# The sliding branch between the units of V, the other branch in four banks, low parts on VectorE alone

## The chip, the cores and the metric

The kernel runs on the 8 cores of one Trainium2 chip. Each core computes 128 of the 1024 tokens of the output; keys and values it computes for all tokens itself, so the cores exchange nothing. The time is that of the slowest core, in microseconds of the device.

## The reference

One decoder layer for x of 1024 x 2048 (h is the normalised and conditioned x):

```python
proj = h @ w_in                      # fq fk fv flog sq sk sv g_fox g_swa m_fox m_swa
o_fox = forgetting_attention(fq, fk, fv, flog)        # 8 heads of 128, causal, decay by cumsum(log_sigmoid(flog))
o_swa = sliding_window_attention(sq, sk, sv, sinks)   # 16 query heads of 64, window 128
y_fox = (o_fox * silu(g_fox)) @ w_br_fox
y_swa = (o_swa * silu(g_swa)) @ w_br_swa
merged = sigmoid(m_fox) * y_fox + sigmoid(m_swa) * y_swa
z = alpha * x + gate * (merged @ w_out)
out = layer_norm(z) * ln_g + ln_b
```

All products are of float32 quality. The kernel gets it by splitting each operand into a high part in fp32r (a rounded float32) and a low part, the rest, and adding three products: high by high, high by low, low by high.

## The kernel before

The weights come as **pieces** of 128 x 512 float32. A table, `ALL`, names 516 pieces in the order in which TensorE uses them, and behind each the tasks that follow it. Two neighbours are one DMA (a pair, 512 KB), issued by SyncE into a ring of raw buffers: 3 at first, 4 more once the first piece of the last head's V has been used, 6 more after its second. For each piece ScalarE makes the high part (L629), then VectorE the low part (L915), then TensorE multiplies. Every engine walks the same table. Three pieces are split ahead of TensorE; from the position `TAIL` on this grows to eight, with five more buffers for parts.

What stands in the table, in order: the units of K and V of heads 1 to 7, four pieces each (kinds `K`, `V`; 24 products of 128 x 128 by 128 x 512 each, L1283), and between them the `own` pieces, which multiply only the core's 128 tokens (queries, gates, `m0` to `m7` for the two merge gates). The attention of head h stands among the pieces of head h+1 (`v_turn`, `scores`, `p_turn`, `p_v`). At the end stand the last head's V, four pieces in a row; 32 pieces `ys` of the sliding branch, with the last head's attention among them; 32 pieces `yf` of the other branch; 64 pieces `out`. `ys` and `yf` are four column blocks n of eight pieces c each. One block is a sum in one PSUM bank; `y_out` on VectorE multiplies it by its merge gate (L1197), and for `yf` adds both (L1199, L1201). `m_turn` transposes the merged block and splits it for the `out` pieces (L1206).

From `TAIL` on the low part of every third piece is made by GpSimd (`POOL_LO`, L603) and not by VectorE. The merge gates were stored to DRAM (`stage`) and are fetched by ScalarE's DMA queue (`fetch`, L787) when h's space has come free; x, gate, ln_g and ln_b are loaded likewise (`end_load`). `tasks_of` puts some tasks of ScalarE and VectorE a few positions later than TensorE's.

Tensors in the rows: `w_raw` and `late_f` hold raw pieces, `w_hi`, `w_lo` and `late_r` their parts; `units`, `own_bank`, `score_banks` and `turn_bank` are PSUM; `own_bank` is W0, `turn_bank` T, `score_banks` SB, `units` U in the code.

Of the kernel before, what the change touches and what calls it, by code (L numbers as in the profile page):

```python
# [63 lines left out]
OWN_JOBS = ["fq0", "fq1", "sq0", "sk", "sv", "gs0", "gf0", "gf1", "sq1", "gs1"] + [f"m{n}" for n in range(8)]  # L64
# [8 lines left out]
             ((19, 20), (21,), (22,)), ((23,), (24,), (25,), (26,), (27, 28, 29)))  # L73


def make_schedule():
# [24 lines left out]
    for n, (unit, width) in enumerate(zip(units, groups)):  # L101
# [33 lines left out]
LATE_TASKS = {("ys", 0, 4): [("v_turn", 7, 0)], ("ys", 1, 0): [("v_turn", 7, 1)], ("ys", 1, 3): [("scores", 7)],  # L135
              ("ys", 2, 3): [("p_turn", 7)], ("ys", 2, 7): [("p_v", 7)], ("ys", 3, 2): [("end_load", "lng")],
              ("ys", 3, 4): [("fox_turn", 2)], ("ys", 3, 6): [("end_load", "lnb")], ("yf", 0, 3): [("end_load", "x")]}
END = [((kind, n, c), LATE_TASKS.get((kind, n, c), []) + ([("m_turn", n - 1)] if kind == "yf" and n and c == 7 else [])
        + ([("y_out" if kind == "ys" else "yf_out", n + 4 * (kind == "yf"))] if c == 7 else []))
       for kind in ("ys", "yf") for n in range(4) for c in range(8)]  # L140
END += [(("out", n, c), [("m_turn", 3)] if (n, c) == (0, 7) else [("z_out", n)] if c == KD - 1 else [])
# [1513 lines left out]
```

## Time and profile before

| | |
|---|---|
| median of 3 runs | 922.06 us (920.47 to 923.85) |
| the profiled execution | 922.18 us |
| its span, slowest core (core 1) | 920.6 us (all cores 910.7 to 920.6) |
| TensorE busy | 845.5 us (92%) |
| VectorE busy | 552.6 us (60%), 803 instructions |
| ScalarE busy | 428.2 us (47%) |
| GpSimd busy | 72.5 us (8%), 71 instructions |
| DMA | 195.58 MB, mean 212 GB/s |

All times of the rows are microseconds from the start of the span of core 1, the slowest. Busy shares over the whole span mix the opening, the long middle and the end; the rows are taken from the end, from the start of the last head's V at about 762 us on.

```profile
PE   3889999988999999999999899999999999898883
...
DVE  3546665356553346676566556765665453688996
...
POOL 1000000000000000000000000000000000355651
...
DMA  7999976325445346776666476857576456999971
```

These four lines of the page cut the span into 40 slices of 23 us, with the busy share in tenths. In the last seven VectorE, GpSimd and the DMA engines are busier than in the middle, and TensorE is less so.

### The profile page before, as it was taken

The numbers are of one execution on the slowest core, as the hardware profiler recorded it, in microseconds if no ns is written. First come the engines' busy times: TensorE is split into PE (matmuls) and PEld (weight loads), VectorE is DVE, ScalarE is ACT, GpSimd is POOL, SyncE is SP. The second block draws the span as 40 slices with busy tenths as digits, with TensorE's granted clock in tenths as the row PEclk, the third lists the DMA queues.
The fourth block names the chain that finished last, engine by engine and source line by source line (L and its number), as shares of the span: only waits on it lengthen the run. The fifth ranks groups of instructions, "written<-read, shape, count | busy, mean of one in ns | idle before, by whom it ended". The sixth has DMA issues, their size and how long they took to land.

```text
span 920.6 us, 14254 instructions; the slowest of 8 cores (910.7 to 920.6 us)
## 1 busy us (share of the span) xinstructions
PE 845.5 (92%) x4332; PEld 652.7 (71%) x4332; DVE 552.6 (60%) x803; ACT 428.2 (47%) x722; POOL 72.5 (8%) x71
## 2 busy tenths in 40 slices
PE   3889999988999999999999899999999999898883
PEld 1366666666778887777787687878787888686662
DVE  3546665356553346676566556765665453688996
ACT  2522322243553345545445445555545553567761
POOL 1000000000000000000000000000000000355651
PEclk9989999989999999999999999999999999999997
DMA  7999976325445346776666476857576456999971
GB/s 219 334 332 334 305 239 207 117 94 180 138 137 162 106 156 191 234 204 206 194 219 217 154 213 215 244 181 229 181 238 203 150 162 218 323 318 317 338 243 46
DMA packets 52202, 195.58 MB, mean 212 GB/s; under 512 B 6160, under 2 KB 8856, under 8 KB 49824
## 3 DMA queue, kind: packets, MB, share of 16 engines
q1 hardware_dynamic: 44096, 181.52, 62.5%
q10 hardware_dynamic: 8032, 13.15, 4.3%
q8 instruction: 37, 0.61, 0.3%
q14 instruction: 37, 0.30, 0.1%
HBM read 188.88 MB, written 5.77 MB: 211 GB/s over the span
## 4 chain that ended last, share of the span: by engine, by line
PE 70%; DVE 10%; DMA 9%; issue 5%; ACT 4%; SPq 1%; DVEq 0%; ACTq 0%
PE units L1283 31%; PE own_bank L1272 6%; PE own_bank L1274 5%; PE own_bank L1273 5%; DMA w_raw<-w_main 5%; DVE w_lo L915 3%; PE turn_bank L1297 3%; DMA x_raw<-x_turned 3%; PE units L1272 2%; PE units L1274 2%; PE units L1273 2%; ACT w_hi L629 2%; DMA ada_ring<-w_ada_tiles 1%; PE score_banks L1267 1%; PE own_bank L1283 1%
## 5 line engine op out<-in xcount | busy, mean ns | idle before, releaser
L915 DVE TENSOR_TENSOR w_lo<-w_raw,w_hi 128x512 fp32r<-128x512 f32 x333 | 223.3, 695 | 186.6 <-ACT w_hi L629 185.5
L629 ACT CAST w_hi<-w_raw 128x512 fp32r<-128x512 f32 x335 | 199.0, 621 | 212.1 <-PE units L1283 101.0
L1283 PE MATMUL units<-h_hi,w_hi 128*128 128x512 f32 x480 | 157.2, 409 | 4.7 <-DVE w_lo L915 2.7
L1283 PE MATMUL units<-h_lo,w_hi 128*128 128x512 f32 x480 | 152.5, 399 | 0.0
L1283 PE MATMUL units<-h_hi,w_lo 128*128 128x512 f32 x480 | 152.1, 398 | 0.0
L1272 PE MATMUL own_bank<-w_hi,h_hi 128*128 128x512 f32 (+1 forms) x288 | 115.9, 402 | 19.0 <-DVE w_lo L915 17.6
L1273 PE MATMUL own_bank<-w_lo,h_hi 128*128 128x512 f32 (+1 forms) x288 | 111.4, 387 | 0.0
L1274 PE MATMUL own_bank<-w_hi,h_lo 128*128 128x512 f32 (+1 forms) x288 | 111.3, 387 | 0.0
L1283 PEld LDWEIGHTS units<-h_lo,w_hi 128*128 128x128 f32 x480 | 91.4, 190 | 22.3
L1283 PEld LDWEIGHTS units<-h_hi,w_lo 128*128 128x128 f32 x480 | 91.0, 190 | 22.3
L1283 PEld LDWEIGHTS units<-h_hi,w_hi 128*128 128x128 f32 x480 | 87.6, 191 | 23.9 <-issue 6.2
L1272 PEld LDWEIGHTS own_bank<-w_hi,h_hi 128*128 128x128 f32 x288 | 54.6, 190 | 42.6 <-issue 32.2
L1274 PEld LDWEIGHTS own_bank<-w_hi,h_lo 128*128 128x128 f32 x288 | 54.9, 191 | 12.0
L1273 PEld LDWEIGHTS own_bank<-w_lo,h_hi 128*128 128x128 f32 x288 | 54.9, 190 | 10.5 <-issue 1.0
L1115 DVE SCALAR_TENSOR_TENSOR gate_acc<-w_raw,c_sb,gate_acc 128x512 f32<-128x512 f32 x60 | 45.0, 750 | 23.8 <-DMA w_raw<-w_main 20.5
L672 ACT ACTIVATE h_hi<-work,mod 128x1024 fp32r<-128x1024 f32 x16 | 18.4, 1152 | 52.5 <-DVE work L969 52.5
L603 POOL TENSOR_TENSOR late_r<-late_f,late_r 128x512 fp32r<-128x512 f32 x21 | 31.4, 1498 | 138.6 <-ACT late_r L629 138.6
L609 POOL MEMSET v_hi<- 128x512 f32 x4 | 2.1, 528 | 493.5 <-PE turn_bank L1274 493.5
L629 ACT CAST late_r<-late_f 128x512 fp32r<-128x512 f32 x53 | 30.5, 620 | 16.1 <-PE units L1274 12.8
L915 DVE TENSOR_TENSOR w_lo<-late_f,w_hi 128x512 fp32r<-128x512 f32 x35 | 34.1, 1004 | 5.9 <-ACT w_hi L629 5.3
L915 DVE TENSOR_TENSOR late_r<-late_f,late_r 128x512 fp32r<-128x512 f32 x32 | 31.7, 1023 | 7.7 <-ACT late_r L629 7.4
L1272 PE MATMUL units<-late_r 128*128 128x512 f32 x62 | 26.2, 422 | 6.9 <-DVE late_r L915 5.8
(279 smaller groups left out, 1202.7 us busy)
## 6 DMA issues: line engine op xcount, KB each, us to landing
w_raw<-w_main SPq DMA_DIRECT2D x208, 512.0 KB, 4.6
late_f<-w_main SPq DMA_DIRECT2D x50, 512.0 KB, 14.1
ada_ring<-w_ada_tiles SPq DMA_DIRECT2D x11, 2048.0 KB, 16.9
ada_more<-w_ada_tiles SPq DMA_DIRECT2D x5, 2048.0 KB, 17.5
x_raw<-x_turned SPq DMA_DIRECT2D x8, 1024.0 KB, 17.5
staged<-staging ACTq DMA_DIRECT2D x18, 256.0 KB, 2.4
w_raw<-w_start SPq DMA_DIRECT2D x8, 384.0 KB, 19.1
late_f<-staged ACTq DMA_DIRECT2D x12, 256.0 KB, 14.0
```

Source lines behind the costliest of these rows:

```text
L603: nc.gpsimd.tensor_tensor(slot_lo[w_slot(w)], raw, slot_hi[w_slot(w)].bitcast(F32), ALU.subtract).then_inc(S["pool_lo"], 1)
L609: nc.gpsimd.memset(kz_hi.bitcast(F32), 0.0)
L629: nc.scalar.copy(slot_hi[w_slot(w)], raw).then_inc(S["piece_hi"], 1)
L672: nc.scalar.activation(h_hi[:, k, :], work[:, k % 2, :], ACT.Identity, bias=mod[:, 0, k:k + 1]).then_inc(S["h_hi_ready"], 1)
L915: tt(slot_lo[w_slot(w)], raw, slot_hi[w_slot(w)].bitcast(F32), ALU.subtract).then_inc(S["piece_lo"], 1)
L1115: ins = stt(out=gate_acc[:], in0=raw, scalar=c_sb[:, r:r + 1], in1=gate_acc[:], op0=ALU.mult, op1=ALU.add)
L1267: return nc.tensor.transpose(dst, src, ident[:])
L1272: mm(dst, s_hi, m_hi_, start=start, stop=False, skip_group_check=True)
L1273: mm(dst, s_hi, m_lo_, start=False, stop=False, skip_group_check=True)
L1274: return mm(dst, s_lo, m_hi_, start=False, stop=stop, skip_group_check=True)
L1283: last = mm(banks[a], w, h[:, k, halves[a]], start=(k == 0 and part == 0), stop=(stop and part == 2))
L1297: last = mm(T[g:g + 32, 0:2 * P], c_sb[:, r:r + 1].broadcast_to([P, 32]), ada_tile(k)[:, r, :], start=(r < 4), stop=(r >= KD - 4), skip_gr ...
```

## The change

The `ys` pieces move: eight stand behind each of the last head's four pieces of V. The sliding result is turned ahead of them, behind the last head's K, into the two score banks, and its parts lie where the probabilities' parts lay. All four sums of `ys` use W0 one after the other; the four sums of `yf` have a bank each, and `YF_ORDER` puts their last pieces near the end of the 32 (the first seven pieces of blocks 0, 1 and 2, four of block 3, then the rest in turn). The last head's attention stands among the last `ys` and the `yf` pieces. The merge gates of the sliding branch (`m4` to `m7`) are computed ahead of the others and fetched one by one into the space of the sliding branch's raw inputs. GpSimd makes no low parts. ln_g and ln_b are loaded among the `out` pieces.

```diff
-OWN_JOBS = ["fq0", "fq1", "sq0", "sk", "sv", "gs0", "gf0", "gf1", "sq1", "gs1"] + [f"m{n}" for n in range(8)]
+OWN_JOBS = ["fq0", "fq1", "sq0", "sk", "sv", "gs0", "gf0", "gf1", "sq1", "gs1"] + [f"m{n}" for n in (4, 5, 6, 7, 0, 1, 2, 3)]
...
+V_TASKS = {(0, 3): [("fox_turn", 0)], (0, 6): [("fox_turn", 1)], (0, 7): [("y_out", 0)], (1, 1): [("m_load", 2)],
+           (1, 3): [("end_load", "m")], (1, 7): [("y_out", 1)], (2, 1): [("m_load", 3)], (2, 3): [("end_load", "gate")],
+           (2, 7): [("y_out", 2)], (3, 3): [("v_turn", 7, 0)], (3, 6): [("v_turn", 7, 1)], (3, 7): [("y_out", 3)]}
...
+            if c == 3 and head == 7:
+                late = late + [("swa_turn", 0), ("swa_turn", 1)]
+            if c == 1 and head == 7:
+                early = early + [("m_load", 0), ("m_load", 1)]
...
+    for c in range(4):
+        put(("V", FOX_HEADS - 1, c), *{0: [("og_f",)], 3: [("v_out", 7)]}.get(c, []))
+        for i in range(8):
+            put(("ys", c, i), *V_TASKS.get((c, i), []))
...
+YF_ORDER = [(n, c) for n in range(3) for c in range(7)] + [(3, c) for c in range(4)]
+YF_ORDER += [(0, 7), (3, 4), (1, 7), (3, 5), (2, 7), (3, 6), (3, 7)]
+LATE_TASKS = {("yf", 0, 1): [("scores", 7)], ("yf", 0, 5): [("end_load", "x")], ("yf", 1, 1): [("p_turn", 7)],
+              ("yf", 1, 6): [("p_v", 7)], ("yf", 2, 3): [("fox_turn", 2)], ("yf", 3, 6): [("m_turn", 0)],
+              ("out", 0, 1): [("m_turn", 1)], ("out", 0, 4): [("m_turn", 2)], ("out", 0, 7): [("m_turn", 3)],
+              ("out", 1, 8): [("end_load", "lng")], ("out", 1, 12): [("end_load", "lnb")]}
...
-TAIL = len(SCHEDULE) - 1
+TAIL = POSITION["V", FOX_HEADS - 1, 2] + 1
...
-TAIL_PAIR, END_PAIR = len(SCHEDULE) // 2 + 1, len(SCHEDULE) // 2 + 5
+TAIL_PAIR, END_PAIR = [POSITION["V", FOX_HEADS - 1, c] // 2 + 4 * (c + 1) for c in range(2)]
...
-POOL_LO = [w for w in range(TAIL_W, len(W_ITEMS)) if w % 3 == 0]
...
-        y_banks = (U[:, 0, :], U[:, 1, :], W0[:])
+        y_banks = (W0[:],) * 4 + (U[:, 0, :], U[:, 1, :], W0[:], U[:, 2, :])
...
-        out_banks = (U[:, 2, :], U[:, 3, :], U[:, 0, :], U[:, 1, :])
+        out_banks = (U[:, 3, :], U[:, 0, :], U[:, 1, :], U[:, 2, :])
...
-                for w in POOL_LO:
-                    pool_split(w)
...
+                def m_load(n):
+                    if n >= 2:
+                        act.wait_ge(S["y_read"], n - 1)
...
+                    fetch(m_gate[n], ("own_out", f"m{n + 4}"), m_loaded[n])
...
                 def y_chunk(kind, n, c):
...
-                        if b >= 3:
-                            pe.wait_ge(S["y_read"], b - 2)
-                        elif b == 0:
+                        if b == 0:
+                            own_read_wait(pe, OWN_JOBS[-1])
+                            pe.wait_ge(S["og_s_low"], 2)
+                        elif b < 4:
+                            pe.wait_ge(S["y_read"], b)
```

TensorE around the last head's second piece of V. Before, transposes of both branches' results stand between pieces of V and nothing else (L1283: products of V; L1267: transposes):

```order
L1283 MATMUL units<-h_hi,w_lo 128x512 x2
L1267 MATMUL score_banks<-ident,o_fox 128x128 x3
L1267 MATMUL turn_bank<-ident,o_swa 128x128 x4
L1283 MATMUL units<-h_hi,w_hi 128x512 x2
L1283 MATMUL units<-h_lo,w_hi 128x512 x2
L1283 MATMUL units<-h_hi,w_lo 128x512 x2
```

Now the end of the first eight sliding pieces stands there (L1277 to L1279: the three products of one piece with `pt_hi` and `pt_lo`, now the sliding result's parts; L1272: transposes; L1288: products of V):

```order
L1279 MATMUL own_bank<-w_hi,pt_lo 128x512
L1272 MATMUL score_banks<-ident,o_fox 128x128 x3
L1277 MATMUL own_bank<-w_hi,pt_hi 128x512
L1278 MATMUL own_bank<-w_lo,pt_hi 128x512
L1279 MATMUL own_bank<-w_hi,pt_lo 128x512
L1288 MATMUL units<-h_hi,w_hi 128x512 x2
```

A sliding piece now stands directly ahead of V's next piece, and the transposes of the sliding result have gone to an earlier place.

ScalarE from the last head's exponential on. Before (L629: high parts; L736, L738: table load and exponential; L746: copies of the turned probabilities):

```order
L736 ACTIVATE var<-std 128x8
L738 ACTIVATE scratch,row_sum<-score_banks,neg_max 128x1024 [waits max_ready]
L629 CAST late_r<-w_raw 128x512 [waits raw_loaded_2,piece_used] x2
L629 CAST late_r<-w_raw 128x512 [waits raw_loaded_0,piece_used]
L629 CAST w_hi<-w_raw 128x512 [waits raw_loaded_0,piece_used]
L629 CAST w_hi<-w_raw 128x512 [waits raw_loaded_1,piece_used]
L746 CAST pt_hi<-score_banks 128x512 [waits p_turned,pv_done]
```

Now (L622, L729, L731, L741 are these; L820 the loads of x):

```order
L729 ACTIVATE var<-std 128x8
L731 ACTIVATE scratch,row_sum<-score_banks,neg_max 128x1024 [waits max_ready]
L622 CAST w_hi<-late_f 128x512 [waits raw_loaded_3,piece_used]
L820 DMA o_swa<-x_own 128x512 [waits swa_turned,q_turned]
L820 DMA o_swa<-x_own 128x512
L820 DMA q_nat<-x_own 128x512 x2
L622 CAST late_r<-late_f 128x512 [waits raw_loaded_3,piece_used]
L622 CAST late_r<-late_f 128x512 [waits raw_loaded_7,piece_used] x2
L741 CAST pt_hi<-score_banks 128x512 [waits p_turned,pv_done,piece_used]
```

The four loads of x stand between the exponential and the copies, with a high part ahead of them and three behind.

VectorE at the end of the other branch. Before (L1199, L1201: one sum of both branches; L915: low parts; L1206: the low part of a turned merged block):

```order
L1199 TENSOR_TENSOR staging<-units,late_f 128x512 [waits piece_used,m_loaded_4,staged_out_0,staged_out_1]
L1201 TENSOR_TENSOR late_f<-late_f,staging 128x512 [waits y_read]
L915 TENSOR_TENSOR late_r<-late_f,late_r 128x512 [waits merged_ready,piece_hi]
L915 TENSOR_TENSOR late_r<-w_raw,late_r 128x512 [waits piece_hi] x2
L915 TENSOR_TENSOR w_lo<-w_raw,w_hi 128x512 [waits piece_hi] x2
L1206 TENSOR_TENSOR late_r<-score_banks,late_r 128x512 [waits m_hi_ready]
L1199 TENSOR_TENSOR staging<-own_bank,late_f 128x512 [waits piece_used,m_loaded_5]
L1201 TENSOR_TENSOR late_f<-late_f,staging 128x512 [waits y_read]
```

Now (L1204, L1206: the sums; L921: low parts; L1211: the turned block):

```order
L1204 TENSOR_TENSOR staging<-units,late_f 128x512 [waits piece_used,m_loaded_4,staged_out_0,staged_out_1]
L1206 TENSOR_TENSOR late_f<-late_f,staging 128x512 [waits y_read]
L921 TENSOR_TENSOR late_r<-w_raw,late_r 128x512 [waits merged_ready,piece_hi]
L921 TENSOR_TENSOR late_r<-w_raw,late_r 128x512 [waits piece_hi]
L1204 TENSOR_TENSOR staging<-units,late_f 128x512 [waits piece_used,m_loaded_5]
L1206 TENSOR_TENSOR late_f<-late_f,staging 128x512 [waits y_read]
L921 TENSOR_TENSOR late_r<-w_raw,late_r 128x512 [waits merged_ready,piece_hi]
L921 TENSOR_TENSOR w_lo<-w_raw,w_hi 128x512 [waits piece_hi]
L1204 TENSOR_TENSOR staging<-own_bank,late_f 128x512 [waits piece_used,m_loaded_6]
L1206 TENSOR_TENSOR late_f<-late_f,staging 128x512 [waits y_read]
L921 TENSOR_TENSOR w_lo<-w_raw,w_hi 128x512 [waits merged_ready,piece_hi]
L1211 TENSOR_TENSOR late_r<-score_banks,late_r 128x512 [waits m_hi_ready]
```

Before, five low parts stood between the first sum and the first turned block, and no second sum. Now two more sums stand there, with two low parts behind the first, two behind the second and one behind the third.

## Rows read from the trace of the kernel before

**Rows 1.** The table of stages, core 1: length, busy time of each engine (instructions), granted clock, DMA

```profile
762.00:786.00 24.00, 24.00 (x113) 19.58 (x112) 7.78 (x12) 7.09 (x12) 1.29 (x1) 1.00 0.72 222
...
786.00:906.00 120.00, 103.69 (x451) 80.71 (x451) 102.76 (x117) 79.58 (x141) 61.91 (x41) 0.97 0.87 287
```

**Rows 2.** Waits of TensorE from 762 to 906 us: total, times, longest

```profile
PE units L1272 <- DVE late_r L915: 5.8, 4, 3.4
...
PE turn_bank L1267 <- DVE v_lo L1063: 2.7, 1, 2.7
PE own_bank L1272 <- DVE late_r L915: 2.3, 1, 2.3
...
PE turn_bank L1272 <- DVE pt_lo L1080: 0.5, 1, 0.5
```

**Rows 3.** Groups by shape, 786 to 906 us: busy us, mean ns, idle before

```profile
L915 DVE TENSOR_TENSOR w_lo<-late_f,w_hi 128x512 fp32r<-128x512 f32 x35 | 34.1, 1004 | 5.9 <-ACT w_hi L629 5.3 <-DVE late_f L1201 0.2 <-DVE z_stats L1216 0.2
L915 DVE TENSOR_TENSOR late_r<-late_f,late_r 128x512 fp32r<-128x512 f32 x31 | 31.0, 1033 | 5.9 <-ACT late_r L629 5.6 <-DVE late_f L1201 0.2 <-DVE z_stats L1216 0.2
L603 POOL TENSOR_TENSOR late_r<-late_f,late_r 128x512 fp32r<-128x512 f32 x20 | 30.1, 1509 | 26.5 <-ACT late_r L629 26.5
```

**Rows 4.** Timeline of GpSimd: start, us, instruction, idle before it

```profile
848.08 3.44 POOL L603 TENSOR_TENSOR late_r<-late_f,late_r 128x512 fp32r<-128x512 f32 x2 [0.24 <-ACT late_r L629]
...
891.41 1.29 POOL L603 TENSOR_TENSOR late_r<-late_f,late_r 128x512 fp32r<-128x512 f32 x1 [5.45 <-ACT late_r L629]
```

**Rows 5.** Timeline of VectorE, low parts

```profile
850.30 2.98 DVE L915 TENSOR_TENSOR late_r<-late_f,late_r 128x512 fp32r<-128x512 f32 x3
...
887.03 1.88 DVE L915 TENSOR_TENSOR w_lo<-late_f,w_hi 128x512 fp32r<-128x512 f32 x3
```

**Rows 6.** The table of stages in steps of 4 us

```profile
764.00:768.00 4.00, 4.00 (x19) 3.23 (x18) 3.08 (x4) 0.86 (x3) 0.00 (x0) 1.00 0.18 66
...
796.00:800.00 4.00, 2.48 (x9) 2.18 (x10) 3.85 (x6) 1.57 (x4) 1.90 (x2) 0.73 1.03 335
800.00:804.00 4.00, 4.00 (x17) 3.19 (x16) 2.71 (x4) 1.98 (x4) 1.29 (x1) 0.85 1.02 340
...
884.00:888.00 4.00, 1.24 (x3) 1.08 (x4) 3.83 (x5) 0.56 (x2) 1.26 (x1) 0.82 1.00 320
888.00:892.00 4.00, 4.00 (x14) 3.14 (x14) 2.81 (x5) 2.48 (x4) 0.59 (x1) 0.75 0.68 260
```

**Rows 7.** Timeline of TensorE: first two pieces, last product

```profile
786.04 0.39 PE L1272 MATMUL units<-w_hi,late_r 128*128 128x512 f32 x1
...
786.74 0.40 PE L1272 MATMUL units<-w_hi,late_r 128*128 128x512 f32 x1
...
906.05 0.40 PE L1274 MATMUL units<-w_hi,late_r 128*128 128x512 f32 x1
```

**Rows 8.** The chain of waits: one piece of V

```profile
774.24 5.60 PE units L1283 x24
```

**Rows 9.** Timeline of ScalarE: fetches, table load, exponential

```profile
780.83 2.15 ACTq L787 DMA_DIRECT2D late_f<-staged  x4
783.12 1.14 ACT L629 CAST late_r<-late_f 128x512 fp32r<-128x512 f32 x2 [1.84 <-issue]
...
805.34 1.28 ACT L736 ACT_TABLE_LOAD   x1
...
806.75 1.10 ACT L738 ACTIVATE scratch<-score_banks,neg_max 128x1024 f32<-128x1024 f32 x1
```

**Rows 10.** Timeline of VectorE: maximum, one sum of both branches

```profile
804.02 1.23 DVE L1071 TENSOR_REDUCE neg_max<-score_banks 128x1 f32<-128x1024 f32 x1 [1.30 <-PE score_banks L1274]
...
847.19 0.68 DVE L1199 TENSOR_TENSOR staging<-units,late_f 128x512 f32<-128x512 f32 x1
...
848.84 1.53 DVE L915 TENSOR_TENSOR w_lo<-late_f,w_hi 128x512 fp32r<-128x512 f32 x1 [0.17 <-DVE late_f L1201]
```

**Rows 11.** Pairs asked for from 766 to 772 us: time to landing

```profile
DMA to landing us min/median/max: 3.5/4.9/6.4
```

More of the change, by code:

```diff
@@ L126, in make_schedule @@
     assert not left
-    for c, tasks in enumerate(([("og_f",)], [("fox_turn", 0), ("swa_turn", 0)],
-                               [("fox_turn", 1), ("swa_turn", 1), ("end_load", "m")], [("v_out", 7), ("end_load", "last m")])):
-        put(("V", FOX_HEADS - 1, c), *tasks)
+    for c in range(4):
+        put(("V", FOX_HEADS - 1, c), *{0: [("og_f",)], 3: [("v_out", 7)]}.get(c, []))
+        for i in range(8):
+            put(("ys", c, i), *V_TASKS.get((c, i), []))
     return rows
 SCHEDULE = make_schedule()
[L135 to L141, printed above, removed]
+YF_ORDER = [(n, c) for n in range(3) for c in range(7)] + [(3, c) for c in range(4)]
[4 more added lines that the diff above has]
+              ("out", 1, 8): [("end_load", "lng")], ("out", 1, 12): [("end_load", "lnb")]}
+END = [(("yf", n, c), LATE_TASKS.get(("yf", n, c), []) + ([("yf_out", 4 + n)] if c == 7 else [])) for n, c in YF_ORDER]
+END += [(("out", n, c), LATE_TASKS.get(("out", n, c), []) + ([("z_out", n)] if c == KD - 1 else []))
         for n in range(4) for c in range(KD)]
@@ L173 @@
     _ring = _ring[1:] + _ring[:1]
-POOL_LO = [w for w in range(TAIL_W, len(W_ITEMS)) if w % 3 == 0]
-LO_NUMBER = {}
-for _w in range(len(W_ITEMS)):
-    LO_NUMBER[_w] = (_w in POOL_LO, sum((v in POOL_LO) == (_w in POOL_LO) for v in range(_w + 1)))
 LATER_MID = {"scalar": {"s_scores": 1}, "vector": {}}
@@ L806, in end_load @@
                 def end_load(part):
                     if part == "lng":
-                        act.wait_ge(S["pv_done"], FOX_HEADS)
-                        act.dma_start(lng[:], ln_g.broadcast_to([P, D])).then_inc(L["lng"], 16)
+                        product_wait(act, "V", FOX_HEADS - 1)
+                        act.dma_start(lng, ln_g.broadcast_to([P, D])).then_inc(L["lng"], 16)
                     elif part == "lnb":
-                        act.wait_ge(S["fox_turned"], 3)
-                        act.dma_start(lnb[:], ln_b.broadcast_to([P, D])).then_inc(L["lnb"], 16)
-                    elif part in ("m", "last m"):
-                        last_v_wait(act, 1 if part == "m" else 2)
-                        for n in (range(4) if part == "m" else range(4, 8)):
-                            fetch(m_gate[n], ("own_out", f"m{(n + 4) % 8}"), m_loaded[n])
+                        act.dma_start(lnb, ln_b.broadcast_to([P, D])).then_inc(L["lnb"], 16)
+                    elif part == "m":
+                        last_v_wait(act, 1)
+                        for n in range(4, 8):
+                            fetch(m_gate[n], ("own_out", f"m{n - 4}"), m_loaded[n])
+                    elif part == "gate":
+                        last_v_wait(act, 2)
+                        for n in range(4):
+                            fetch(gate_b[n], ("gate_out", n), L["gate"])
```

103 lines of the change are left out of this document (53 added, 50 removed).

## The prediction

> **What bounds the kernel now.** I read the table of stages first [rows 1]. From 762 to 786 us TensorE is busy all the time, VectorE 7.8 of 24 us. From 786 to 906 us TensorE is busy 103.7 of 120 us and VectorE 102.8: time is lost with the last 128 pieces, the products of both branches and of the output. Of TensorE's 16.3 us without work the waits [rows 2] name the largest, and VectorE ends each of them, mostly with the low part of a piece.
>
> Why VectorE is that busy shows in its rows by shape [rows 3]: a low part takes 1.0 us on average here. The timeline takes this mean apart. Where GpSimd sits idle (886.0 to 891.4 us, [rows 4]) three low parts take 1.88 us, 0.69 for the first and 0.60 for each behind it [rows 5]. Beside two low parts of GpSimd's own (848.1 to 851.5 us, [rows 4]) three take 2.98 us. One of GpSimd's thus costs VectorE up to 1.1 us and relieves it of 0.60. In the Trainium skill the page "SBUF — State Buffer", Who interferes with whom, gives the cause: a tensor_tensor of VectorE with both inputs in SBUF contends with GpSimd's reads for one port, and whichever comes second stands still until the first has ended. By that rule, the trace agrees. Another page, "Perfetto Trace Analysis", Optimizing Scalar/DVE Operations, speaks for leaving work on GpSimd where VectorE is full, with the doubt that between these two it may not help; if it did help here, taking 41 low parts back would cost VectorE 41 x 0.60 = 25 us where the rows give 8 us won.
>
> The queues are the second limit. Their share goes from 0.18 (764 to 768 us) to about 1.0 and falls between 888 and 892 us [rows 6]. TensorE ends at 906.45 us [rows 7], 16 us later, with some 22 pieces in buffers. So transfers don't bind the end, but a kernel that uses pieces much faster meets them.
>
> Behind TensorE's last product stands a chain on VectorE and the store: 920.6 - 906.45 = 14.2 us. The change leaves it alone: ln_g and ln_b are asked for some 40 pieces ahead of the end (28 us), 1 MB each.
>
> **The change part by part.**
>
> 1. TensorE's work is moved, none is added. A piece takes 0.70 us (786.04 to 786.74, [rows 7]), a piece of V 5.60 us [rows 8]. From the start of the last head's V, at about 762.0, to 906.45 us are 144.5 us. Of these 16.3 are waits. Two stretches stand at a lower mean granted clock, 0.73 and 0.85 over 8 us and 0.82 and 0.75 over another 8 [rows 6], between the levels of 1.2 and 2.4 GHz: 4 us x (0.27 + 0.15 + 0.18 + 0.25) = 3.4 us lost. What is left, 124.8 us, is work and hand-overs that both kernels have.
>
> 2. All low parts on VectorE: 124 in place of 83 in this stretch, as 41 are GpSimd's [rows 1]. The two largest groups of VectorE's are 66 in 65.1 us [rows 3], so 83 take some 82 us. 124 x 0.60 = 74 us: 8 us of VectorE won, and the pieces of 1.8 us that TensorE waited behind are gone. GpSimd did nothing else here.
>
> 3. The sliding pieces between the pieces of V: a block of nine is 5.6 + 8 x 0.70 = 11.2 us of TensorE against 9 x 0.60 = 5.4 us of low parts, where before VectorE had room up to 786 and none behind. With part 2 this takes away the 16.3 us of waits and the 3.4 us of clock. What is late next I looked for by following each engine's list with the durations of the rows.
>
> 4. Four fetches behind sliding piece (1, 3) stand on ScalarE, where three pieces are split ahead. They block it: four took 2.15 us, and its next instruction came 1.84 us late [rows 9]. Three pieces last 2.1 us; a high part of 0.62, a low part of 0.69 and an estimated 0.2 of hand-overs leave 0.6 to spare, so TensorE loses 2.15 - 0.6 = 1.5 us. Two more fetches stand in the K stage beside copies of V: by the same count up to 1.1 us, nothing if the copies come early. I take 0.6.
>
> 5. The two turns of V's last head stand 3 pieces apart in place of 4, each with a high part, a low part and a place in two lists: TensorE waits 0.6 us for the second and 1.0 us for the scores. Before, one wait of 2.7 us stood here [rows 2].
>
> 6. From the scores to the last product with V. ScalarE has in a row: its wait for the maximum over the scores (1.23 us, [rows 10]), table load and exponential (805.34 to 808.0 us, 2.7 us, [rows 9]), a high part, the four fetches of x (2.6 us, an estimate between the 2.15 above and a little more behind full queues), three high parts, and only then two copies of the turned probabilities: 1.3 + 2.7 + 0.55 + 2.6 + 1.65 + 1.05 = 9.9 us. VectorE's copies stand behind one more high and low part: 12.5 us. TensorE gets there after twelve pieces and a turn, 9.2 us: 3.3 us of wait (bounds 0.5, as before [rows 2], and 4).
>
> 7. The end of the other branch. The last pieces of its four sums stand two apart, and each sum costs VectorE 1.65 us (847.19 to 848.84, [rows 10]). Between the end of the first sum's products and the low part of the first turned block stand three sums and five low parts: 3 x 1.65 + 5 x 0.60 + 0.60 = 8.6 us. TensorE needs that block after six pieces and a turn, 4.6 us: a wait of 4.1 us, and 0.9 us for the second block, behind the fourth sum. I take 5.0 (bounds 2, if sums and low parts overlap better, and 6). Before, these hand-overs were spread, with 2.3 us as the longest on this bank [rows 2].
>
> 8. Clock: behind the two waits of 3 to 4 us it may fall as it did behind the one of 3.4 us [rows 2, 6], which cost 1.7. I take 2.1 us for both together (0 to 3.4).
>
> 9. A new wait: the four sliding sums share one bank, so each waits until VectorE has read the last. A piece of V, 5.6 us, stands between and hides it.
>
> The transfers: the first pair for the new buffers is asked for when V's first piece has been used, as before. It is needed after seven pieces and two turns, 5.6 us; the first of four such pairs landed after 3.5 us [rows 11], and 1.5 us of high and low part follow. From then on the queues are full, and by 816 us as many bytes are in as before. TensorE stands there some ten pieces behind what has landed. I cost it at nothing.
>
> Sum: 124.8 + 0.6 + 1.5 + 1.6 + 3.3 + 5.0 + 2.1 = 138.9 against 144.5 us, that is -5.6. The profiled execution took 922.18 us (span 920.6), the median of the runs is 922.06. So 916.5 us.
>
> **The rivals.**
>
> A. Nearly all that was lost is won. Waits 6 and 7 come out at their lower bounds and the clock holds: 124.8 + 0.6 + 1.5 + 1.6 + 0.5 + 2 = 131.0, or -13.5: 908.6 us. For it speaks that VectorE has 8 us more room; against it that its list has the sums in a row.
>
> B. The queues bind. They are full from 768 us in both kernels, with the same bytes but for two fetches moved ahead (0.5 MB, 1.6 us at the 335 GB/s of [rows 6]), and they start 0.7 us later for a turn. If TensorE's end stays 16 us behind theirs, the gain is 1 us: 921 us. For it: a share of 1.0 over 120 us. Against it: the pieces that lie ready when they end.
>
> C. Slower: three ahead is too few for eight sliding pieces in a row. Each hand-over in the stretch of V would pass on to TensorE: two copies on ScalarE (1.1 us), seven fetches (3.9), two low parts on VectorE (1.3), 6.3 us, of which 2 are in my sum; and the clock falls behind three of them, 4.8 us. 916.5 + 4.3 + 4.8 = 925.6 us. It decides where a high part starts over 0.6 us after its buffer came free. Against it: up to 786 us TensorE is busy 24 of 24 us with the same three ahead [rows 1], though with fewer such pieces in a row.
>
> D. The slow low parts come from full queues and not from GpSimd, and stay at 1.0 us. From 808 us on VectorE has 88 of them and 20 us of other work (102.8 - 82.5): it ends at 916.5 us, 10 later than TensorE now: 932 us. Against it: the three in 1.88 us stand where the share is 1.00 [rows 5, 6].
>
> **How the numbers follow.** The forecast has 0.51, A 0.17, B 0.14, C 0.15, D 0.03. Faster by over 0.3% (2.8 us, what runs of this kernel can tell, so below 919.3 us): A and nearly all of the forecast, 0.65. Within 0.3%: B and the rest of the forecast, 0.17. Slower: C and D, 0.18. The forecast's own range is 911 to 920 us. The one that holds 8 of 10 reaches to A and leaves out D and most of C: 908 to 923 us.
>
> **What would show it.** Low parts of 0.7 us at most through the end: part 2 against D. From 762 to 808 us no wait of TensorE over 1 us but at the four fetches: part 4 against C. Some 3 us ahead of the last product with V, released by VectorE's copy of the probabilities: part 6. Some 4 us ahead of the first output piece, released by the low part of the turned block: part 7. The transfers' end near 890 us, TensorE's some 10 us behind it: the forecast against B. I am wrong if TensorE waits for transfers while it works on the other branch, or if the stretch of V ends later than 812 us.

## The result and the profile after

| | before | after |
|---|---|---|
| median | 921.07 us (919.59 to 936.54, 9 runs) | 917.12 us (912.17 to 934.19, 9 runs) |
| on a second chip | 920.95 us (11 runs) | 912.76 us (911.06 to 916.43, 6 runs) |

The ratio of after to before is 0.9932 with an interval of 0.991 to 0.9955: 6 us faster, 4 to 8 by the interval. On the second chip it is 0.9912 (0.9887 to 0.9936). In some executions, whatever the kernel, the cores of one die (cores 0 to 3 or 4 to 7) run at a lowered clock: the ratios leave these executions out (the medians without them are 921.0 and 915.0 us), and such dies are left out of what is compared below. After is therefore read at core 1 (span 910.0 us; the other cores of its die 902.3 to 913.2), before at core 1 too, as in the rows (920.6 us).

The stages of core 1 in the trace of after (length, busy time of each engine with its instructions, granted clock, DMA share, GB/s), to be held against [rows 1]:

```profile
762.00:786.00 24.00, 22.42 (x101) 17.78 (x100) 16.34 (x27) 12.10 (x22) 0.00 (x0) 1.00 0.78 248
...
810.00:834.00 24.00, 21.66 (x103) 17.64 (x103) 17.14 (x30) 15.13 (x29) 0.00 (x0) 0.93 0.98 300
834.00:858.00 24.00, 19.35 (x84) 15.22 (x83) 21.44 (x35) 14.31 (x26) 0.00 (x0) 0.93 1.00 331
...
sum 134.00, PE 123.49 PEld 98.66 DVE 104.80 ACT 83.99 POOL 0.00; mean PE 20.58 PEld 16.44 DVE 17.47 ACT 14.00 POOL 0.00
```

GpSimd (POOL) is idle; VectorE's work now begins with V's first piece (16.3 of 24 us up to 786, before 7.8) and is 104.8 us from 762 us on, before 7.8 + 102.8 = 110.5. TensorE's worst stage is 834 to 858 us.

Its waits on core 1, 755 to 900 us (total, times, longest), the answer to [rows 2]:

```profile
PE units L1277 <- DVE late_r L1211: 4.7, 1, 4.7
PE own_bank L1277 <- DVE w_lo L921: 1.6, 1, 1.6
PE turn_bank L1277 <- DVE pt_lo L1086: 1.4, 1, 1.4
PE units L1277 <- DVE late_r L921: 1.2, 2, 0.9
PE score_banks L1482 <- DVE q_lo L1073: 0.9, 1, 0.9
PE turn_bank L1272 <- DVE v_lo L1069: 0.7, 1, 0.7
```

That is 10.5 us in place of 16.3, and nearly half of it is one wait: for the low part of the first turned block. VectorE's largest group by shape, low parts, 786 to 896 us, the answer to [rows 3]:

```profile
L921 DVE TENSOR_TENSOR late_r<-late_f,late_r 128x512 fp32r<-128x512 f32 x45 | 28.9, 685 | 11.3 <-ACT late_r L622 11.3
```

They take 0.685 us each where before they took 1.00 to 1.03. The stretch from the turns of the sliding result to the last product went from 144.5 to 137.3 us: TensorE starts it at 759.07 us, and its last product is

```profile
895.93 0.39 PE L1279 MATMUL units<-late_r 128*128 128x512 f32 x1
```

### The profile page after: what moved, and what is told of

Its sections match the earlier page's. It is cut to its first block, busy times and chain, and to the rows that moved or that the text cites. A ratio compares the mean times of both kernels' runs of the same rounds, so it can differ in the third digit from the quotient of the medians.

```text
span 932.2 us, 14269 instructions; the slowest of 8 cores (902.3 to 932.2 us)
## 1 busy us (share of the span) xinstructions
PE 865.5 (93%) x4332; PEld 670.0 (72%) x4332; DVE 547.8 (59%) x845; ACT 429.2 (46%) x722; POOL 9.3 (1%) x29
## 4 chain that ended last, share of the span: by engine, by line
PE 70%; DMA 9%; DVE 9%; issue 6%; ACT 4%; SPq 1%; DVEq 0%; ACTq 0%
PE units L1288 30%; PE own_bank L1277 6%; DMA w_raw<-w_main 6%; PE own_bank L1279 6%; PE own_bank L1278 6%; PE turn_bank L1302 4%; DVE w_lo L921 3%; DMA x_raw<-x_turned 3%; ACT w_hi L622 2%; PE own_bank L1288 2%; PE units L1277 1%; PE score_banks L1272 1%; PE units L1278 1%; PE units L1279 1%; PE score_banks L1288 1%
## 5 line engine op out<-in xcount | busy, mean ns | idle before, releaser
L921 DVE TENSOR_TENSOR w_lo<-w_raw,w_hi 128x512 fp32r<-128x512 f32 x341 | 226.2, 688 | 193.0 <-ACT w_hi L622 191.3
L622 ACT CAST w_hi<-w_raw 128x512 fp32r<-128x512 f32 x341 | 202.4, 620 | 223.3 <-PE units L1288 112.3
L1288 PE MATMUL units<-h_hi,w_hi 128*128 128x512 f32 x480 | 159.7, 415 | 5.8 <-DVE w_lo L921 2.8
L1288 PE MATMUL units<-h_lo,w_hi 128*128 128x512 f32 x480 | 155.5, 406 | 0.0
L1288 PE MATMUL units<-h_hi,w_lo 128*128 128x512 f32 x480 | 155.4, 406 | 0.0
L1277 PE MATMUL own_bank<-w_hi,h_hi 128*128 128x512 f32 (+1 forms) x288 | 115.6, 401 | 16.5 <-DVE w_lo L921 15.2
L1279 PE MATMUL own_bank<-w_hi,h_lo 128*128 128x512 f32 (+1 forms) x288 | 111.2, 386 | 0.0
L1288 PEld LDWEIGHTS units<-h_hi,w_lo 128*128 128x128 f32 x480 | 94.0, 196 | 22.4
L1288 PEld LDWEIGHTS units<-h_lo,w_hi 128*128 128x128 f32 x480 | 93.6, 195 | 22.2
L1288 PEld LDWEIGHTS units<-h_hi,w_hi 128*128 128x128 f32 x480 | 90.3, 197 | 24.8 <-issue 6.7
L1277 PEld LDWEIGHTS own_bank<-w_hi,h_hi 128*128 128x128 f32 x288 | 54.6, 190 | 39.9 <-issue 29.5
L1279 PEld LDWEIGHTS own_bank<-w_hi,h_lo 128*128 128x128 f32 x288 | 54.8, 190 | 11.7
L1278 PEld LDWEIGHTS own_bank<-w_lo,h_hi 128*128 128x128 f32 x288 | 54.9, 191 | 10.5 <-issue 1.0
L921 DVE TENSOR_TENSOR w_lo<-late_f,w_hi 128x512 fp32r<-128x512 f32 x49 | 31.5, 685 | 9.8 <-ACT w_hi L622 9.3
L921 DVE TENSOR_TENSOR late_r<-late_f,late_r 128x512 fp32r<-128x512 f32 x45 | 28.9, 685 | 12.0 <-ACT late_r L622 12.0
L622 ACT CAST w_hi<-late_f 128x512 fp32r<-128x512 f32 x49 | 29.0, 621 | 11.1 <-PE units L1288 5.3
L622 ACT CAST late_r<-late_f 128x512 fp32r<-128x512 f32 x45 | 26.1, 620 | 12.6 <-PE own_bank L1279 5.6
L1277 PE MATMUL turn_bank<-v_hi,pt_hi 128*128 128x128 f32 (+1 forms) x96 | 26.4, 275 | 1.4 <-DVE pt_lo L1086 1.4
## 6 DMA issues: line engine op xcount, KB each, us to landing
w_raw<-w_start SPq DMA_DIRECT2D x8, 384.0 KB, 18.9
```

The costliest lines, as they stand in the source:

```text
L622: nc.scalar.copy(slot_hi[w_slot(w)], raw).then_inc(S["piece_hi"], 1)
L921: tt(slot_lo[w_slot(w)], raw, slot_hi[w_slot(w)].bitcast(F32), ALU.subtract).then_inc(S["piece_lo"], 1)
L1277: mm(dst, s_hi, m_hi_, start=start, stop=False, skip_group_check=True)
L1278: mm(dst, s_hi, m_lo_, start=False, stop=False, skip_group_check=True)
L1279: return mm(dst, s_lo, m_hi_, start=False, stop=stop, skip_group_check=True)
L1288: last = mm(banks[a], w, h[:, k, halves[a]], start=(k == 0 and part == 0), stop=(stop and part == 2))
```

## The experiments

Each kernel was run beside the kernel before on the same chip. The three groups below are three chips, A, B and C (a "call" in the expectations is the runs on one of them). The last column takes each die by itself: its slowest core, median over the dies on which no core's mean granted clock was below 0.97. Chip C is read by this column.

| chip | kernel | median, us | ratio to before (interval) | slowest core of a die, us |
|---|---|---|---|---|
| A | before | 920.92 | | 917.7 |
| A | old_order_vector | 912.75 | 0.9912 (0.9884 to 0.994) | 909.4 |
| A | new_order_gpsimd | 920.38 | 0.999 (0.9973 to 1.0008) | 917.5 |
| A | x_later | 912.81 | 0.9904 (0.9878 to 0.9929) | 909.5 |
| A | sums_apart | 911.18 | 0.9898 (0.9871 to 0.9925) | 908.2 |
| B | before | 920.95 | | 917.2 |
| B | old_order_again | 914.68 | 0.9924 (0.9903 to 0.9945) | 911.0 |
| B | after_again | 912.76 | 0.9912 (0.9887 to 0.9936) | 909.6 |
| B | fetch_at_v | 911.82 | 0.9893 (0.9874 to 0.9912) | 908.8 |
| B | all_moves | 910.90 | 0.9888 (0.9867 to 0.9909) | 908.4 |
| C | before | 930.88 | | 917.9 |
| C | old_order_apart | 946.36 | 1.0162 (1.009 to 1.0233) | none |
| C | after_ln_last | 928.05 | none given | 909.4 |
| C | all_moves_again | 917.24 | 0.9834 (0.9744 to 0.9924) | 907.4 |
| C | moves_ln_last | 918.36 | 0.9884 (0.9803 to 0.9965) | 904.8 |

### The two halves of the change apart

The old order with all low parts on VectorE:

```diff
-POOL_LO = [w for w in range(TAIL_W, len(W_ITEMS)) if w % 3 == 0]
+POOL_LO = []
```

> The kernel before, in its old order, with all low parts on VectorE: part 2 of the change alone. My theory (GpSimd's low parts block VectorE's, one costs it up to 1.1 us and relieves it of 0.60): low parts at 0.69 us or 0.60 in a row, VectorE busy some 95 us from 786 to 906 in place of 102.8, TensorE's waits of 16.3 us fall by about 5, time 4 to 6 us below before. Rival 1 (full queues make them slow): low parts stay at 1.0 us, time 8 us or more above before. Rival 2 (the order alone gives the gain, VectorE's eased load counts only with it): low parts at 0.69 us, time within 1.5 us of before.

And the new order with every third low part on GpSimd again, from `TAIL` on (the same line put back into the changed kernel):

> The changed kernel with every third low part of the end on GpSimd again: part 3 (the order and the banks) alone. Theory: low parts at 1.0 us on average again; in the stretch of V that is hidden, but the waits behind the sums at the end of the other branch grow with 5 low parts from 4.7 to some 6 us, others come back: 4 to 8 us above the changed kernel, so near before. Rival (the order gives all of the gain and GpSimd's help is worth its price): within 2 us of the changed kernel. If this run and the one in the old order without GpSimd each lie 3 us below before, the two parts add up.

The first alone gave 8 us, more than the 4 to 6 expected; the second alone nothing. So the two parts do not add up from 3 us each. To see whether the order adds anything on top, the first was run again beside the changed kernel:

> The kernel before with every low part on VectorE, on the same chip as the changed kernel this time. Theory 1, the new order is worth something by itself (as the prediction's parts 3 to 7 have it): the changed kernel is at least 2 us below this one. Theory 2, the whole gain comes from the low parts and the order only exchanges spread waits for two crowded ones: this kernel is level with the changed one or up to 5 us below it. Taken alone it gave 912.75 us beside a before of 920.9, so about 8 us below before is expected here.

> The changed kernel as it is, as the measure of the others of this call. By its first runs 917 us, 4 us below before. By theory 1 it is the lower of this and the old order with all low parts on VectorE, by theory 2 the higher or level, and the waits in its trace stand again at the four fetches (1.6 us), the copies of the probabilities (1.4) and the first turned block (4.7).

The medians are 914.68 against 912.76 us, with intervals that overlap almost wholly (0.9903 to 0.9945 and 0.9887 to 0.9936). Theory 1 asked for at least 2 us, theory 2 for none or the other sign; what is measured, 1.9 us of medians, can't be told from nothing. The gain of the change is that of the low parts, and the order adds something between -2 and +4 us.

The traces say the same more sharply. A span also holds what differs from core to core ahead of the stretch: in the trace of before the eight cores reach the last head's V between 751.0 and 762.1 us. Here is the stretch alone, from the end of the last product ahead of that V to the end of the last product, over all eight cores of each trace:

| kernel | stretch, us: median (lowest to highest) |
|---|---|
| before | 145.3 (143.5 to 147.6) |
| new_order_gpsimd | 145.9 (142.6 to 146.7) |
| old_order_vector | 137.6 (137.1 to 139.8) |
| old_order_again | 138.8 (136.3 to 140.3) |
| after_again | 137.2 (135.3 to 141.3) |

With GpSimd's low parts no core is under 142.6 us, without them none is over 141.3, in either order. The order moves the medians by less than 2 us.

TensorE's waits on core 1 show why. With the old order and GpSimd out (755 to 900 us):

```profile
PE units L1272 <- DVE late_r L915: 3.0, 3, 1.4
PE units L1272 <- DVE w_lo L915: 2.7, 3, 1.0
PE score_banks L1475 <- DVE q_lo L1067: 1.3, 1, 1.3
...
PE units L1272 <- DVE late_r L1206: 0.5, 1, 0.5
```

These and the groups not shown come to 11.3 us, in twelve waits of at most 1.4 us (15.1 us in old_order_again, the longest 1.9); the changed kernel has 10.5 us in seven, one of them 4.7. With the new order and GpSimd in (755 to 905 us) the wait for the turned block is there too (4.8 us) and the others are longer, 18.9 us in all:

```profile
PE units L1290 <- DVE late_r L1224: 5.1, 2, 4.8
PE units L1290 <- DVE late_r L934: 3.6, 3, 2.9
PE own_bank L1290 <- DVE w_lo L934: 3.4, 2, 1.9
```

So the wait for the turned block comes with the order, not with the low parts.

### Is it contention, or only that GpSimd is slow?

GpSimd's low parts took 1.5 us each [rows 3], so two accounts fit the gain: they slowed VectorE's, or they merely came late. Against the second stands the trace of before: on none of its eight cores is a wait of TensorE in the stretch ended by GpSimd. To test the first, the old order with all low parts on VectorE was given a GpSimd that works as much as before and on which nobody waits:

```diff
+        apart = sb("apart", [P, HALF])
...
-                for w in POOL_LO:
-                    pool_split(w)
+                for w in range(TAIL_W, len(W_ITEMS)):
+                    if w % 3 == 0:
+                        pool.wait_ge(S["piece_hi"], w + 1)
+                        own(nc.gpsimd.tensor_tensor(apart[:], apart[:], apart[:], ALU.subtract))
```

> The kernel before with every low part on VectorE, and GpSimd beside it subtracting a buffer of its own (128 x 512, all zero) from itself 41 times, once for every third piece, where its low parts stood. Nobody waits for these. Contention (GpSimd's two-input operations slow VectorE's): low parts of VectorE take about 1.0 us again in the end, VectorE has all 124 of them, so this kernel is slower than the 913 to 915 us of the same kernel without it, by 8 to 17 us: 922 to 931. Latency (the old low parts only came late because GpSimd is slow at them, and VectorE's were slow for another reason): low parts stay at 0.68 us and the time at 913 to 915 us.

Its ratio to before is 1.0162 (1.009 to 1.0233) where the kernel without those 41 instructions has 0.9912 and 0.9924: some 22 us. Some of that is clock (0.955 in the mean on core 0), so it is read at core 3, which kept 0.979. This core spans 921.4 us where the other kernel's cores span 901.5 to 909.2, its stretch takes 155.7 us where the other's take 137.1 to 139.8, and in it VectorE is busy 129.9 us where it was 104.5 (core 1 of old_order_vector). VectorE's groups by shape on core 3, 790 to 900 us (busy us, mean ns, idle before):

```profile
L919 DVE TENSOR_TENSOR w_lo<-late_f,w_hi 128x512 fp32r<-128x512 f32 x41 | 34.4, 883 | 0.8 <-DVE late_f L1205 0.5 <-issue 0.3
L919 DVE TENSOR_TENSOR late_r<-late_f,late_r 128x512 fp32r<-128x512 f32 x43 | 32.3, 804 | 0.5 <-DVE z_stats L1220 0.3 <-DVE late_f L1205 0.2
...
L1205 DVE TENSOR_TENSOR late_f<-late_f,staging 128x512 f32<-128x512 f32 x4 | 4.3, 1084 | 0.4
L1210 DVE TENSOR_TENSOR late_r<-score_banks,late_r 128x512 fp32r<-128x512 f32 x4 | 2.7, 680 | 0.0
```

No tensor is shared, and nobody waits for GpSimd, yet VectorE's low parts go from 0.685 us to 0.88 and 0.80 in the two largest groups. The expectation was wrong in its sizes: each low part takes less than the 1.0 us expected, the whole costs more than the 8 to 17 us (the lowest of twelve runs is 933.02 us). By the busy times it is 25.4 us, an estimate of 0.6 us for each of GpSimd's 41 instructions. The last two rows are the clean comparison: the sum of two arrays in SBUF (L1205) takes 1.08 us, while the one with an input in PSUM (L1210) stays at 0.68. The Trainium skill has the same line in "SBUF — State Buffer", Who interferes with whom: one input from SBUF doesn't contend with GpSimd, two do. Contention is shown, and costs 12 us or more here (921.4 against 909.2), where VectorE has all of its own work besides. Latency as the account of the gain has nothing for it in any trace, though no run priced it alone.

### The crowded places, one at a time

x is loaded 14 pieces later, behind piece (2, 5), away from the probabilities:

```diff
-LATE_TASKS = {("yf", 0, 1): [("scores", 7)], ("yf", 0, 5): [("end_load", "x")], ("yf", 1, 1): [("p_turn", 7)],
+LATE_TASKS = {("yf", 0, 1): [("scores", 7)], ("yf", 2, 5): [("end_load", "x")], ("yf", 1, 1): [("p_turn", 7)],
```

> The changed kernel with the four loads of x moved from behind piece (0,5) to behind piece (2,5) of the other branch, past the last product with V. TensorE waited 1.4 us ahead of that product (I had expected 3.3). Theory (issuing the loads holds ScalarE only for what its queue cannot cover, 0.8 us here and not 2.6): the wait falls to 0.6 or so, time 0.5 to 1.5 us less than the changed kernel, by 2.4 if the clock then stays up. Rival (the wait comes from the place of the copies in the two lists, not from the loads): the wait stays at 1.2 us or more and the time is the same.

The wait for the probabilities went from 1.4 to 0.6 us, and the one for the turned block from 4.7 to 5.5, on all eight cores alike (0.55 to 0.59 and 5.5 to 5.8): what TensorE wins ahead of a crowd on VectorE it waits for in it. So the loads did cause the first wait, and the time gains nothing that can be told (0.9904 of before; the changed kernel 0.9912 on chip B).

The last pieces of the other branch's sums were set three apart:

```diff
-YF_ORDER = [(n, c) for n in range(3) for c in range(7)] + [(3, c) for c in range(4)]
-YF_ORDER += [(0, 7), (3, 4), (1, 7), (3, 5), (2, 7), (3, 6), (3, 7)]
+YF_ORDER = [(n, c) for n in range(3) for c in range(7)]
+YF_ORDER += [(0, 7), (3, 0), (3, 1), (1, 7), (3, 2), (3, 3), (2, 7), (3, 4), (3, 5), (3, 6), (3, 7)]
...
-              ("yf", 1, 6): [("p_v", 7)], ("yf", 2, 3): [("fox_turn", 2)], ("yf", 3, 6): [("m_turn", 0)],
-              ("out", 0, 1): [("m_turn", 1)], ("out", 0, 4): [("m_turn", 2)], ("out", 0, 7): [("m_turn", 3)],
+              ("yf", 1, 6): [("p_v", 7)], ("yf", 2, 3): [("fox_turn", 2)], ("yf", 3, 2): [("m_turn", 0)],
+              ("yf", 3, 5): [("m_turn", 1)], ("out", 0, 4): [("m_turn", 2)], ("out", 0, 7): [("m_turn", 3)],
```

> The changed kernel with the four sums of the other branch three pieces apart in place of two, the first of them four pieces earlier, and the first two turns of merged blocks two or more positions earlier. Theory (the 4.7 us wait ahead of the first output piece is VectorE's list: three sums and five low parts ahead of the first turned block): the wait falls to 0 to 1.5 us in all, the granted clock stays up behind it, time 3 to 5 us less than the changed kernel. Rival (VectorE has no room there in all, and its backlog only shows elsewhere): the same 4 to 5 us of waits, spread behind the first output pieces, time within 1.5 us of the changed kernel.

The wait went from 4.7 us to 1.5 (1.7 in all), while waits for ordinary low parts grew from 1.2 us to 2.5 + 0.8. The gain of 3 to 5 us isn't there: the time is 1.3 to 1.6 us under x_later, the nearest kernel on that chip, with intervals that overlap (0.9871 to 0.9925 and 0.9878 to 0.9929). The rival describes it better.

The four fetches were moved from piece (1, 3) to piece (1, 7), in front of V's third piece:

```diff
-           (1, 3): [("end_load", "m")], (1, 7): [("y_out", 1)], (2, 1): [("m_load", 3)], (2, 3): [("end_load", "gate")],
+           (1, 7): [("y_out", 1), ("end_load", "m")], (2, 1): [("m_load", 3)], (2, 3): [("end_load", "gate")],
```

> The changed kernel with the four fetches of the merge gates issued behind sliding piece (1, 7), beside V's third piece (5.6 us of TensorE), in place of behind piece (1, 3). If the prediction's part 4 is right (the four issues hold ScalarE 2.15 us with only three pieces split ahead), the wait of TensorE for a low part at about 784 us, 1.58 us long, is gone and the time falls by 1.5 us. If the wait comes from the low parts' place on VectorE and not from the fetches, it stays, and the time with it.

The wait at 784 us is gone, on all eight cores (core 1: no wait of TensorE from 771 to 805 us), so the fetches caused it. The time fell by 0.9 us, less than the 1.5, and no more than the runs can tell from nothing. On core 1 another wait is there, in after_again (0.97 us) as here, TensorE's timeline:

```profile
770.73 0.47 PE L1277 MATMUL own_bank<-w_hi,pt_hi 128*128 128x512 f32 x1 [1.63 <-DVE w_lo L921]
```

and on ScalarE, just ahead of it, the cause:

```profile
769.18 1.14 ACT L622 CAST w_hi<-late_f 128x512 fp32r<-128x512 f32 x2 [1.77 <-DMA late_f<-w_main]
```

It is the first pair of the new buffers, which lands late. In the trace of after core 1 has none of it, but cores 0, 2, 4 and 6 have (1.74, 1.42, 2.21 and 1.33 us).

### Everything moved apart, and a new bound

All of these together, with V's turns four pieces apart and the attention's steps one or two pieces later:

> The changed kernel with every crowded place moved apart: the four fetches beside V's piece, V's two turns four pieces apart, the scores one piece later, the probabilities one and the product with V two pieces later, x loaded behind that, the last pieces of the other branch's sums three apart. If each wait of the trace goes by itself, 1.6 + 0.4 + 0.5 + 1.0 + 3.5 us of waits and 3 us of clock go, 10 us below the changed kernel, about 907. If the waits come back elsewhere because VectorE is nearly full through the end, it stands level with the kernel with only the sums apart, 3 to 6 us below the changed kernel, about 911 to 913.

It took 910.90 us, 1.9 below the changed kernel where 10 were hoped for; the second expectation is the nearer one (level with the kernel with only the sums apart, 0.9888 against 0.9898), though its 3 to 6 us were too many. And its reason, VectorE's list, is not the one that the trace gives. TensorE's longest waits were now for two ordinary low parts, at 877 and 888.5 us, and VectorE was idle ahead of the first. Waits of ScalarE on core 1, 810 to 896 us:

```profile
ACT late_r L622 <- DMA late_f<-w_main: 3.3, 2, 2.5
...
ACT w_hi L622 <- DMA w_raw<-w_main: 2.2, 3, 0.8
ACT w_hi L622 <- DMA late_f<-w_main: 1.5, 3, 0.9
...
ACT late_r L622 <- DMA w_raw<-w_main: 0.9, 2, 0.6
```

That is 7.9 us of waiting for raw pieces, between 2.3 and 12.3 on the other cores; in the changed kernel no core of after and after_again has more than 3.6. The queues seem to hold the end. To test it without touching VectorE's or TensorE's lists, ln_g and ln_b (2 MB that no piece needs) were asked for later, in both kernels:

```diff
-              ("out", 1, 8): [("end_load", "lng")], ("out", 1, 12): [("end_load", "lnb")]}
+              ("out", 3, 0): [("end_load", "lng")], ("out", 3, 1): [("end_load", "lnb")]}
```

> The changed kernel with ln_g and ln_b (1 MB each) asked for behind output pieces (3, 0) and (3, 1), 16 pieces ahead of the end, and not behind (1, 8) and (1, 12). The transfers of the weights then end about 6 us earlier. If VectorE's list binds the end of the changed kernel, as the prediction has it, nothing changes beyond 1 us (911 to 914 in this call, 0.991 of before). If the queues bind it, 2 to 4 us go. If the two come too late for VectorE's last chain, it is slower by what they are late.

> The kernel with every crowded place moved apart, and ln_g and ln_b asked for 16 pieces ahead of the end. In the former TensorE waited 1.6 to 2.1 us twice at 875 to 889 us for parts whose raw pieces had just landed. If the queues have become the bound there, these waits go and the time falls by 3 us, to about 908. If they were accidents of VectorE's list, the time stays at 911.

> The kernel with every crowded place moved apart once more, as the measure for the one with ln_g and ln_b later: 911 us, 0.989 of before, with the waits at 875 to 889 us in its trace again on most cores if they come from the queues, and on few if not.

By the last column the changed kernel stays where it was (909.4 us; 909.6 on chip B), the one with everything apart goes from 907.4 to 904.8. The lowest run with everything apart went from 909.0 to 907.6 us. In the trace of all_moves_again seven cores of eight have a late wait of 1.7 to 2.1 us, as expected if it comes from the queues; in that of moves_ln_last no late wait is over 1.3 us on any core. The stretch is 129.9 to 132.3 us on all cores, from 133.4 to 137.8. So the queues bound the second kernel and not the first. TensorE's waits in moves_ln_last, core 4, come to 6.1 us:

```profile
PE units L1277 <- DVE late_r L921: 2.2, 3, 0.8
PE units L1277 <- DVE late_r L1211: 1.7, 2, 1.5
...
```

In after_ln_last the wait of 4.7 us for the turned block stands unchanged (4.6 to 4.7 on cores 2, 3 and 7). moves_ln_last is the fastest kernel found, 5 us below the changed one and 13 below before by that column; by its median over all runs it can't be told from all_moves_again.

## Why the prediction was right, and where it was not

The forecast was 916.5 us, the measured median 917.12 (by the ratio, 0.9932 of 922.06 is 915.8). The number is met; its attribution is not, and that it is met is in part luck: terms that were too large and too small cancel, as the sum at the end of this section shows.

**Part 2 (low parts) was right in its mechanism.** Low parts 0.60 us apart, 0.685 each: as said. VectorE won 5.7 us of busy time (8 forecast), yet this part alone gave 8.2 and 6.3 us of time by the medians of two chips, more than the 5.6 forecast for the whole change. Rival D is out by the same rows: the low parts take 0.685 us while the DMA share is 0.98 to 1.00.

**Part 3 (order) failed as a step.** It let part 2 and the order take away the 16.3 us together, and never priced either alone. What the runs show in its place: the order alone gives 0.5 us of medians, ratio 0.999. Its parts 4 to 7 list what the order costs (1.5 + 1.6 + 3.3 + 5.0), and that list was right in kind: the order removes spread waits and puts as much back in crowds. A second sum, for the old order with part 2, would have asked what the rest of the diff earns.

**Part 4 (four fetches): 1.58 us measured, 1.5 forecast,** at 784.27 us, and it goes when they are moved. The timeline of ScalarE on core 1 of after, the four issues and what came late behind them:

```profile
780.10 2.46 ACTq L782 DMA_DIRECT2D late_f<-staged  x4
782.72 2.18 ACT L622 CAST w_hi<-w_raw 128x512 fp32r<-128x512 f32 x4 [2.12 <-PE own_bank L1279]
```

**Part 5 (V's turns, scores): 0.7 and 0.9 us,** forecast 0.6 and 1.0.

**Part 6 (probabilities): 1.4 us, forecast 3.3. This is the mis-sized term.** The sum laid exponential, high part and fetches end to end (9.9 us on ScalarE). They lie beside each other (ACTq: issues; ACT: work):

```profile
816.87 0.34 ACTq L820 DMA_DIRECT2D o_swa<-x_own  x1
816.87 1.10 ACT L731 ACTIVATE scratch<-score_banks,neg_max 128x1024 f32<-128x1024 f32 x1
817.24 0.59 ACTq L820 DMA_DIRECT2D o_swa<-x_own  x1
817.85 0.60 ACTq L820 DMA_DIRECT2D q_nat<-x_own  x1
...
817.96 0.61 ACT L622 CAST w_hi<-late_f 128x512 fp32r<-128x512 f32 x1
818.48 0.70 ACTq L820 DMA_DIRECT2D q_nat<-x_own  x1
819.34 1.67 ACT L622 CAST late_r<-late_f 128x512 fp32r<-128x512 f32 x3 [0.76 <-PE units L1279]
```

While three of the four went out, ScalarE worked off the exponential and a high part that stood ahead of them in its list. 2.23 us of issues cost at most 0.76 us of idle time, and with the loads elsewhere (x_later) TensorE's wait falls by 0.8. In part 4 only one high part still ran when the issues began, and they cost nearly their whole length.

**Part 7 (end of the other branch): 4.65 us and none for the second block, forecast 4.1 and 0.9.** VectorE on core 1, from the first sum to the turned block:

```profile
838.08 0.68 DVE L1204 TENSOR_TENSOR staging<-units,late_f 128x512 f32<-128x512 f32 x1
838.87 0.69 DVE L1206 TENSOR_TENSOR late_f<-late_f,staging 128x512 f32<-128x512 f32 x1
839.73 1.29 DVE L921 TENSOR_TENSOR late_r<-w_raw,late_r 128x512 fp32r<-128x512 f32 x2 [0.17 <-DVE late_f L1206]
...
846.07 0.68 DVE L1211 TENSOR_TENSOR late_r<-score_banks,late_r 128x512 fp32r<-128x512 f32 x1
```

Three sums and five low parts in a row, as counted: 838.08 to 846.75 is 8.7 us, forecast 8.6 (less the 4.6 us of TensorE that is 4.0, not 4.1). TensorE's first product with the block starts at 846.90 us, with 4.65 us of idle time ahead of it. Rival A, which had this wait at 2 us, is out.

**Part 8 (clock): 3.4 us, forecast 2.1,** at its upper bound. The granted clock fell twice:

```profile
824.00:828.00 4.00, 3.31 (x25) 3.34 (x25) 2.95 (x5) 1.61 (x4) 0.00 (x0) 0.85 0.81 256
828.00:832.00 4.00, 4.00 (x15) 3.17 (x15) 2.84 (x5) 1.24 (x2) 0.00 (x0) 0.73 0.99 306
844.00:848.00 4.00, 1.10 (x4) 0.91 (x5) 3.67 (x6) 0.00 (x0) 0.00 (x0) 0.91 1.02 337
848.00:852.00 4.00, 4.00 (x15) 2.96 (x13) 2.88 (x5) 1.59 (x4) 0.00 (x0) 0.67 1.00 341
```

4 x (0.15 + 0.27 + 0.09 + 0.33) = 3.4 us, between the levels of 1.2 and 2.4 GHz: behind the wait of 1.43 us (824 to 832 us) and behind the one of 4.65 us (844 to 852 us). The fall behind the long wait is also on core 0 of after and on core 1 of after_again, 1.7 us each; the one behind the short wait is on neither, though they waited 1.6 us at the same place. So the term is 1.7 us, what the fall behind the wait of 3.4 us cost [rows 2, 6], and 1.7 more on some cores.

**Part 9 and the transfers:** no sliding sum waits for the shared bank. Rival B is out for this kernel: the share falls in 884 to 892 us (0.87, then 0.08) and TensorE ends 8 us later, where about 10 were forecast. The first pair "at nothing" is a term put too low: it holds on core 1, but four of the eight cores of the same trace wait 1.3 to 2.2 us for it. Rival C is out: the last sliding piece ends at 809.5 us, ahead of 812, with one wait over 1 us in the stretch of V on core 1, and two on the cores where the first pair is late.

The terms of the sum: work 123.4 us left after waits and clock (124.8 and 0.6 forecast), waits 10.5 (11.4 forecast; 1.2 of the 10.5 are late waits for low parts that no part named), clock 3.4 (2.1). The misses cancel: 1.9 too much in part 6, 0.4 in part 7 and 2.0 in work, 1.3 and 1.2 too little in clock and late waits; in all 137.3 for 138.9. The rest of the difference between the two traces of core 1 stands ahead of the stretch, at whose start they are at 762.0 and 759.1 us. That is less than the cores of one trace differ by there (751.0 to 762.1 us in before), so it says nothing of the change; by the ratio the two kernels are 4 to 8 us apart, not the 10.6 of these two spans.

## What to carry to other kernels

Before giving an overloaded VectorE's two-input work to GpSimd, compare VectorE's durations beside GpSimd and without it: here the parts given away cost more than they relieved, and taking them back, one line of code, gave the whole gain. When a change has two halves, price each against the kernel before by itself; an order that only moves waits shows as a list of new waits as long as the old. When waits on one engine have been cleared, ask what transfers stand in the full queue that nobody needs yet: the last 3 us came from asking for 2 MB later. And compare the stretch that a change touches on all cores, not the whole span of one: here it told 142.6 us from 141.3 where the spans overlap.

## What the runs showed of the hardware that I had not expected

- A DMA issue of ScalarE's (0.34 to 0.70 us) runs beside instructions that stand ahead of it and aren't done: 2.2 us of issues cost 0.8 us there, against 2.1 us where only one high part was left.
- The granted clock from 824 to 832 us, behind TensorE's wait for the probabilities: 0.85 and 0.73 in after (wait 1.43 us), 0.56 and 0.58 in sums_apart (1.6 us), but 1.00 in after_again (1.6 us), all on core 1, and no fall there on core 0 of after either (1.58 us). The length of the wait doesn't tell them apart; what does stays open.
- GpSimd slows VectorE from buffers that the two don't share: 41 instructions that nobody waits for took its ratio to before from 0.991 or 0.992 to 1.016.
- The first pair of the new buffers is late on one core of two. In the nine traces of the new order without GpSimd, of the cores 0 and 1, 2 and 3, 4 and 5, 6 and 7 exactly one of each two waits for it, 0.5 to 2.2 us, and each time it is the one that reaches the last head's V later, counted from the start of its own span: 36 of 36. What the two share there was not tested.
